# Loading the S5 state-matrix parameters as contiguous rows with a TensorE transpose, and splitting their dependency buffers

## The chip, the cores and the metric

The kernel runs on all 8 cores of one Trainium2 chip, the same program on each, with no traffic between cores. Each core takes one prompt of 2048 tokens and 16 of the 128 decode sequences. The metric is device time in microseconds of the slowest core.

## What is computed

One hybrid decoder layer on f32 inputs: a root-mean-square norm, one input projection to four groups of 512 channels, a gated causal convolution on three of them, an S5 state-space group on the fourth, an output projection, a SwiGLU feed-forward block of width 2816, and a final norm. The S5 group is what the change touches:

```python
def s5_group(u, h0_re, h0_im, lam_re, lam_im, log_dt, b_re, b_im, c_re, c_im, d_skip, w_glu, b_glu):
    ...
    lam = lax.complex(lam_re, lam_im)                 # 32 groups x 64 states
    dt = jnp.exp(log_dt)[:, None]                     # 32 values, one per group
    lam_bar = jnp.exp(lam * dt)
    b_bar = ((lam_bar - 1.0) / lam)[..., None] * b_mat
    ...
    _, h = lax.associative_scan(_ssm_combine, (a, bu), axis=1)
    y = einsum(c_mat, h).real + d_skip * uf
    z = gelu(y)
    out = z * sigmoid(z @ w_glu + b_glu)
```

The parameters lam_re and lam_im have 2048 values each. On the core they are wanted with 128 partitions (two groups of 64 states) and 16 columns. The 32 values of log_dt are wanted in the same shape, so that each value is repeated on 64 partitions.

## The kernel before

The program is a list of operations per engine, built by `Prog.emit` (called `E`). An operation names the buffers it reads and writes (`Buf`), and `emit` turns them into semaphore waits. Every engine runs its list strictly in order, and so do the two queues that issue transfers: SP (hardware-made descriptors, q1 in the profile) and POOL (software-made, q0). Some transfers share a channel made with `final=True`; a wait on such a channel waits until all transfers of the channel have landed.

The work has five blocks: first the decode tokens (block "s", 128 tokens), then four blocks of 512 prompt tokens. Block "s" also stages all weights from HBM, casts them to bf16 and writes them to scratch memory, which the four prompt blocks read.

Ahead of block "s" stands a start-up, in this order of emission:

- SP loads the decode tokens (`XB`, L226), then the norm gains `G1C`, `G2C`, `G3` (L252 to L254). `G1C` and `G2C` are fetched as 1024 single floats each.
- POOL makes the identity matrix and issues the small loads: `CW` (three), `DV`, `BG` (L256 to L259), then `LR` and `LI` (L260, L261; each fetched transposed, as 2048 single floats), then for each half `LDT` (L263; 1024 single floats, all out of the same 32-float array), `BR` (L266) and `BI` (L269). `LR`, `LI`, `LDT`, `BR` and `BI` share channel `ld` and buffer `b_par`. Then come 32 transfers into `CST`, a part of `SETUPT` (L288: 16 of `cr`, 16 of `ci`; channel `ldc`), and `CCN`, the tile `OSC` (L292).
- SP stages `WGLU` in four slices of 256 KB through three staging tiles `STG` (L308). ACT casts slices 1 and 3 (L314), DVE slices 2 and 4 (L316). The fourth slice waits for the staging tile that ACT's first cast frees, and the first loads of `w_in` wait for staging tiles behind it.
- PE transposes `CST` with eight matmuls (L582), which wait for all of `ldc`, and DVE copies each result (L585). PE transposes `OSC` (L613), DVE copies that (L618, `CCH`) and clears three tiles (L645 to L647). In DVE's list all this stands behind its two `WGLU` casts.
- Block "s" then starts with `rmsnorm_stats_all`, whose first operation is DVE's clearing of `SS` (L670). `prep_part1`, which uses `LR`, `LI` and `LDT`, comes after the first four projection tiles.

Of the kernel before, what the change touches and what calls it, by code (L numbers as in the profile page):

```python
# [10 lines left out]
AF = mybir.ActivationFunctionType  # L11
ALU = mybir.AluOpType
# [128 lines left out]
def build_nc():  # L141
# [13 lines left out]
    lamr_d = dt_in("lamr", [16, 128]).ap()  # L155
    lami_d = dt_in("lami", [16, 128]).ap()
    ldt_d = dt_in("ldt", [16, 2])
# [26 lines left out]
    with ExitStack() as st, nc.allow_non_contiguous_dma(reason="small param layouts"):  # L184
        P = Prog(nc, st)
        sb = lambda n, s, d=F32: st.enter_context(nc.sbuf_tensor(n, s, d))
        E = P.emit
# [7 lines left out]
        def next_bank(pin=False):  # L195
            while True:
                i = bank_i[0] % 8
                bank_i[0] += 1
                if i not in pinned:
                    break  # L200
            if pin:
                pinned.add(i)
            return banks[i], bbufs[i]
# [24 lines left out]
        ld = P.chan(final=True)  # L228
# [3 lines left out]
        identf = sb("identf", [128, 128]); b_identf = Buf("identf")  # L232
# [7 lines left out]
        G3 = sb("G3", [128, D]); G1C = sb("G1C", [128, 8]); G2C = sb("G2C", [128, 8])  # L240
        b_G = Buf("G")
        CW = sb("CW", [128, 4, 3]); DV = sb("DV", [128, 4]); BG = sb("BG", [128, 4])
        LR = sb("LR", [128, 16]); LI = sb("LI", [128, 16]); LDT = sb("LDT", [128, 16])
        BR = sb("BR", [128, 16, 16]); BI = sb("BI", [128, 16, 16])
        b_par = Buf("params")
        b_parm = Buf("params_m")
        b_cst = Buf("CST")
        b_tmp = Buf("ssm_tmp")
# [6 lines left out]
        for kk in range(3):  # L255
            E("pool", lambda e, kk=kk: e.dma_start(out=CW[:, :, kk], in_=bass.AP(convw_d, kk * 512, [[1, 128], [128, 4]])),  # L256
              writes=[b_parm], chan=ldm)
        E("pool", lambda e: e.dma_start(out=DV[:], in_=dsk_d.rearrange("(j p) -> p j", p=128)), writes=[b_parm], chan=ldm)
        E("pool", lambda e: e.dma_start(out=BG[:], in_=bglu_d.rearrange("(j p) -> p j", p=128)), writes=[b_parm], chan=ldm)  # L259
        E("pool", lambda e: e.dma_start(out=LR[:], in_=lamr_d.rearrange("a b -> b a")), writes=[b_par], chan=ld)  # L260
        E("pool", lambda e: e.dma_start(out=LI[:], in_=lami_d.rearrange("a b -> b a")), writes=[b_par], chan=ld)  # L261
        for ee in range(2):
            E("pool", lambda e, ee=ee: e.dma_start(out=LDT[ee * 64:(ee + 1) * 64, :],  # L263
                                                 in_=bass.AP(ldt_d, ee, [[0, 64], [2, 16]])),
              writes=[b_par], chan=ld)
            E("pool", lambda e, ee=ee: e.dma_start(out=BR[ee * 64:(ee + 1) * 64, :, :],  # L266
                                                 in_=bass.AP(br_d, ee * 1024, [[16, 64], [2048, 16], [1, 16]])),
              writes=[b_par], chan=ld)
            E("pool", lambda e, ee=ee: e.dma_start(out=BI[ee * 64:(ee + 1) * 64, :, :],  # L269
                                                 in_=bass.AP(bi_d, ee * 1024, [[16, 64], [2048, 16], [1, 16]])),  # L270
              writes=[b_par], chan=ld)

        b_ssm = Buf("ssmprep")
# [10 lines left out]
        for ri, cd in enumerate((cr_d, ci_d)):  # L284
            for j in range(4):
                for k in range(4):
                    pr = 4 * j + k
                    E("pool", lambda e, ri=ri, cd=cd, j=j, k=k, pr=pr: e.dma_start(  # L288
                        out=CST[k * 16:(k + 1) * 16, ri, j, :].rearrange("p (e q) -> p e q", e=2),
# [89 lines left out]

        def V(fn, eng="dve", extra=()):  # L380
            if deferred[0] is not None:
                deferred[0].append(lambda: E(eng, fn, reads=[b_ssm, b_par] + list(extra), writes=[b_ssm] + list(extra)))
            else:
                E(eng, fn, reads=[b_ssm, b_par] + list(extra), writes=[b_ssm] + list(extra))

        def tt(o, a, b, op, eng="dve", extra=()):
            V(lambda e: e.tensor_tensor(out=o, in0=a, in1=b, op=op), eng, extra)
# [7 lines left out]
        def act(o, a, func, scale=1.0, extra=()):  # L395
            V(lambda e: e.activation(out=o, in_=a, func=func, scale=scale), "act", extra)
# [22 lines left out]
            Vx(lambda e: e.tensor_tensor(out=di, in0=TC, in1=TD, op=ALU.add), [b_tmp], [b_dst])  # L419

        def prep_part1():
            act(DT[:], LDT[:], AF.Exp)
            tt(AA[:], LR[:], DT[:], ALU.mult)
            tt(TH[:], LI[:], DT[:], ALU.mult)
            act(MAG[:], AA[:], AF.Exp)
            range_reduce(T0[:], TH[:], 0.0, TY[:], TI[:], TF[:], TM[:])
            act(T1[:], T0[:], AF.Sin)
            range_reduce(T0[:], TH[:], 0.5 * PI, TY[:], TI[:], TF[:], TM[:])
            act(T2[:], T0[:], AF.Sin)
            tt(L1R[:], MAG[:], T2[:], ALU.mult)  # L430
            tt(L1I[:], MAG[:], T1[:], ALU.mult)
            ts(T0[:], L1R[:], -1.0, ALU.add)
            tt(T1[:], LR[:], LR[:], ALU.mult)
            tt(T2[:], LI[:], LI[:], ALU.mult)
            tt(T1[:], T1[:], T2[:], ALU.add)
            V(lambda e: e.reciprocal(out=T1[:], in_=T1[:]))
            tt(QR[:], T0[:], LR[:], ALU.mult)
            tt(T2[:], L1I[:], LI[:], ALU.mult)
            tt(QR[:], QR[:], T2[:], ALU.add)
            tt(QR[:], QR[:], T1[:], ALU.mult)  # L440
            tt(QI[:], L1I[:], LR[:], ALU.mult)
            tt(T2[:], T0[:], LI[:], ALU.mult)
            tt(QI[:], QI[:], T2[:], ALU.subtract)
            tt(QI[:], QI[:], T1[:], ALU.mult)
            bc = lambda t: t.unsqueeze(2).to_broadcast([128, 16, 16])
            x_ = [b_tmp]
            tt(U0, BR[:], bc(QR[:]), ALU.mult, extra=x_)
            tt(U1, BI[:], bc(QI[:]), ALU.mult, extra=x_)
            tt(BBR, U0, U1, ALU.subtract, extra=x_)
            tt(U0, BI[:], bc(QR[:]), ALU.mult, extra=x_)  # L450
            tt(U1, BR[:], bc(QI[:]), ALU.mult, extra=x_)
            tt(BBI, U0, U1, ALU.add, extra=x_)
            (r0, i0) = CHN[0]
            Vx(lambda e: e.memset(BDR, 0.0), [], [b_bd], "pool")
            Vx(lambda e: e.memset(NBDI, 0.0), [], [b_bd], "pool")
            Vx(lambda e: e.memset(r0, 0.0), [], [b_bl[0]], "pool")
            Vx(lambda e: e.memset(i0, 0.0), [], [b_bl[0]], "pool")
            for ci_ in range(2):
                Vx(lambda e, ci_=ci_: e.memset(CHN[1][ci_], 0.0), [], [b_bl[1]], "pool")
            for ee in range(2):  # L460
                ps_ = slice(ee * 64, (ee + 1) * 64)
                cs_ = slice(ee * 16, (ee + 1) * 16)
                Vx(lambda e, ps_=ps_, cs_=cs_: e.tensor_copy(out=BDR[ps_, :, cs_], in_=BBR[ps_, :, :]), [b_ssm], [b_bd])
                Vx(lambda e, ps_=ps_, cs_=cs_: e.tensor_copy(out=r0[ps_, :, cs_], in_=BBR[ps_, :, :]), [b_ssm], [b_bl[0]])
                Vx(lambda e, ps_=ps_, cs_=cs_: e.tensor_copy(out=i0[ps_, :, cs_], in_=BBI[ps_, :, :]), [b_ssm], [b_bl[0]])  # L465
                Vx(lambda e, ps_=ps_, cs_=cs_: e.tensor_scalar(out=NBDI[ps_, :, cs_], in0=BBI[ps_, :, :], scalar1=-1.0,
                                                               scalar2=None, op0=ALU.mult), [b_ssm], [b_bd])
            l1r = L1R[:].unsqueeze(2).to_broadcast([128, 16, 32])
            l1i = L1I[:].unsqueeze(2).to_broadcast([128, 16, 32])
            cur = 0  # L470
            for s in range(7, -1, -1):
                if s > 0:
                    cmul(CHN[1 - cur], CHN[cur], l1r, l1i, b_bl[1 - cur], b_bl[cur])
                for ri in range(2):
                    src = CHN[cur][ri]
                    b_, bbx = next_bank()
                    for j in range(4):
                        E("pe", lambda e, b_=b_, src=src, j=j: e.matmul(  # L478
                            b_[:, j * 128:(j + 1) * 128],
                            lhsT=src[:, 4 * j:4 * j + 4, :].rearrange("p k c -> p (k c)"),  # L480
                            rhs=identf[:, :], start=True, stop=True),
                          reads=[b_bl[cur], b_identf], writes=[bbx])
                    E("act", lambda e, b_=b_, s=s, ri=ri: e.copy(
                        out=BLT[:, :, s, ri, :], in_=b_[:, :].rearrange("p (j c) -> p j c", j=4)),
                      reads=[bbx, b_blt], writes=[b_blt])
                cur = 1 - cur
            V(lambda e: e.tensor_copy(out=L8R[:], in_=L1R[:]))
            V(lambda e: e.tensor_copy(out=L8I[:], in_=L1I[:]))
            for _ in range(3):
                tt(T0[:], L8R[:], L8R[:], ALU.mult)  # L490
                tt(T1[:], L8I[:], L8I[:], ALU.mult)
                tt(T2[:], L8R[:], L8I[:], ALU.mult)
                tt(L8R[:], T0[:], T1[:], ALU.subtract)
                ts(L8I[:], T2[:], 2.0, ALU.mult)
# [650 lines left out]
```

How the kernel before makes its waits and increments, by code:

```python
                def body(e):  # L120
                    for waits, fn, inc in self.ops[engname]:
                        for k, v in waits:
                            if k in self.final_chans:
                                v = self.final_chans[k].count
                            e.wait_ge(self.sem[k], v)
                        ins = fn(e)
                        if inc is not None:
                            ins.then_inc(self.sem[inc[0]], inc[1])
                    for en, ch in self.finals:
                        if en == engname and ch.count > 0:
                            e.wait_ge(self.sem[ch.key], ch.count)
```

## Time and profile before

| | us |
|---|---|
| median of 2 runs | 1574.45 (1569.56 and 1579.35) |
| the profiled execution | 1571.76 |
| its span, slowest core (core 5) | 1570.2 |
| spans of the eight cores | 1546.3 to 1570.2 |
| granted TensorE clock, mean of each core | 0.810 to 0.815 |

The span runs from the first to the last instruction of one core; the execution's own time lies 1.6 us above it. The rows below are of core 5. "Landing" is the time from a transfer's issue to its completion.

### The profile page before, as it was taken

Reading aid. Unit: us, or ns where it says so; the run is one execution under the profiler, and the core shown is the slowest. Engines: PE = TensorE matmul, PEld = TensorE weight load, DVE = VectorE, ACT = ScalarE, POOL = GpSimd, SP = SyncE. Lnnn points to the kernel's source line nnn. Section 1 sums busy time; section 2 is a strip of 40 time slices with the busy share of each in tenths; the row PEclk is TensorE's granted clock in tenths of the full one; section 3 lists DMA queues with packets and bytes.
Section 4 is the critical chain, followed back from the end, with each engine's and each line's share of the span. In section 5 each row is a group of like instructions: output and inputs, shape, how many; then the busy total and the mean of one; then the engine's idle time right before and its main releaser. Section 6 shows DMA issues by size and latency. Waiting matters only on the chain.

```text
span 1570.2 us, 23068 instructions; the slowest of 8 cores (1546.3 to 1570.2 us)
## 1 busy us (share of the span) xinstructions
PE 1035.2 (66%) x7740; PEld 530.6 (34%) x7740; DVE 510.7 (33%) x1071; ACT 390.1 (25%) x851; POOL 104.2 (7%) x187
## 2 busy tenths in 40 slices
PE   0336534244443274869897978898877898859992
PEld 0226324022210031543342643333543333523340
DVE  0155255245311136214423223532323531421112
ACT  0231533344421310341101342101332111131101
POOL 7010120200023100000000000000000000000000
PEclk9996556555555587969999978999988999979996
DMA  9401510688887422213345322345332344223442
GB/s 60 89 25 40 160 49 6 184 235 255 254 244 232 147 68 79 70 48 121 121 135 161 106 71 94 123 135 153 110 99 74 128 132 133 93 68 121 134 134 81
DMA packets 144387, 187.31 MB, mean 119 GB/s; under 512 B 13518, under 2 KB 106222, under 8 KB 144208
## 3 DMA queue, kind: packets, MB, share of 16 engines
q1 hardware_dynamic: 132800, 152.35, 33.6%
q0 software_dynamic: 11472, 33.49, 7.2%
q8 instruction: 65, 1.06, 0.3%
q14 instruction: 50, 0.41, 0.1%
HBM read 152.94 MB, written 32.85 MB: 118 GB/s over the span
## 4 chain that ended last, share of the span: by engine, by line
PE 39%; DMA 25%; DVE 15%; ACT 9%; issue 7%; POOL 2%; DVEq 1%; ACTq 0%; SPq 0%; POOLq 0%
PE bank L1013 13%; PE bank L1035 8%; DMA RGU<-wgu_s 5%; PE bank L747 4%; DMA STG<-wd 4%; PE bank L915 4%; PE bank L977 3%; ACT XN L672 3%; DMA STG<-wg 3%; DVE L2T L790 3%; DVE SETUPT L416 3%; DMA STG<-wu 2%; DMA RWIN<-win_s 2%; PE bank L691 2%; DMA RW<-wd_s 2%
## 5 line engine op out<-in xcount | busy, mean ns | idle before, releaser
L1013 PE MATMUL bank<-SETUPT,RGU 128*128 128x512 bf16 (+1 forms) x1760 | 394.0, 369 | 111.4 <-ACT RGU L320 37.4
L1013 PEld LDWEIGHTS bank<-SETUPT,RGU 128*128 128x128 bf16 x1760 | 171.7, 104 | 332.8 <-issue 190.4
L747 PE MATMUL bank<-XTO,RWIN 128*128 128x512 bf16 (+1 forms) x640 | 167.1, 391 | 90.7 <-DMA RWIN<-win_s 29.2
L1035 PE MATMUL bank<-RW,ARENA 128*128 128x512 bf16 x748 | 182.0, 391 | 54.5 <-ACT RW L314 27.3
L1019 DVE TENSOR_TENSOR ARENA<-bank,SETUPT 128x512 bf16<-128x512 f32 (+1 forms) x110 | 66.2, 609 | 205.0 <-PE bank L1013 174.6
L747 PEld LDWEIGHTS bank<-XTO,RWIN 128*128 128x128 bf16 x640 | 64.1, 106 | 192.0 <-issue 152.0
L1035 PEld LDWEIGHTS bank<-RW,ARENA 128*128 128x128 bf16 x748 | 69.3, 98 | 166.1 <-issue 107.2
L1017 ACT ACTIVATE SETUPT<-bank 128x512 f32<-128x512 f32 (+1 forms) x110 | 56.8, 527 | 150.2 <-PE bank L1013 145.4
L691 PE MATMUL bank<-identb,XN 128*128 128x128 bf16 x272 | 32.8, 295 | 79.8 <-DVE XN L684 65.1
L977 PE MATMUL bank<-RW,ARENA 128*128 128x512 bf16 x272 | 66.7, 391 | 24.4 <-DVE RW L316 13.7
L1057 POOL DMA_DIRECT2D yp<-SETUPT x16 | 9.2, 576 | 984.0 <-DVE SETUPT L1050 982.5
L320 ACT ACTIVATE RGU<-STG,G2C 128x128 bf16<-128x128 f32 x176 | 53.6, 387 | 63.6 <-DMA wgu_s<-RGU 42.6
L672 ACT ACTIVATE XN<-XB 128x1024 bf16<-128x1024 f32 x27 | 28.5, 1057 | 137.8 <-DVE SS L670 127.0
L915 PE MATMUL bank<-UB,KT 128*128 128x64 bf16 (+1 forms) x560 | 58.9, 277 | 0.0
L915 PEld LDWEIGHTS bank<-UB,KT 128*128 128x128 bf16 x560 | 55.9, 115 | 2.3
L815 ACT CAST ZB<-L2T 128x256 bf16<-128x256 f32 x32 | 13.1, 410 | 174.2 <-DVE L2T L813 172.8
L691 PEld LDWEIGHTS bank<-identb,XN 128*128 128x128 bf16 x272 | 25.1, 132 | 88.8 <-issue 88.8
L323 DVE TENSOR_TENSOR RGU<-STG,G2C 128x1024 bf16<-128x1024 f32 x22 | 26.9, 1225 | 74.0 <-DMA STG<-wu 74.0
L478 PE MATMUL bank<-identf,SETUPT 128*128 128x128 f32 x128 | 25.6, 382 | 35.0 <-DVE SETUPT L465 22.3
L977 PEld LDWEIGHTS bank<-RW,ARENA 128*128 128x128 bf16 x272 | 25.6, 98 | 64.5 <-issue 40.9
L672 ACT ACTIVATE XN<-STG 128x1024 bf16<-128x1024 f32 x18 | 19.0, 1057 | 113.1 <-DVE SS L670 112.0
L320 ACT ACTIVATE RWIN<-STG,G1C 128x128 bf16<-128x128 f32 x128 | 39.0, 388 | 18.6 <-DMA win_s<-RWIN 16.4
(220 smaller groups left out, 964.4 us busy)
## 6 DMA issues: line engine op xcount, KB each, us to landing
RGU<-wgu_s SPq DMA_DIRECT2D x88, 512.0 KB, 3.5
RW<-wd_s SPq DMA_DIRECT2D x176, 128.0 KB, 2.2
RWIN<-win_s SPq DMA_DIRECT2D x64, 256.0 KB, 2.7
STG<-wg SPq DMA_DIRECT2D x22, 512.0 KB, 7.5
STG<-wu SPq DMA_DIRECT2D x22, 512.0 KB, 6.4
wgu_s<-RGU POOLq DMA_DIRECT2D x22, 512.0 KB, 7.6
STG<-wd SPq DMA_DIRECT2D x44, 256.0 KB, 4.2
STG<-w_in SPq DMA_DIRECT2D x16, 512.0 KB, 5.1
```

The costliest lines, as they stand in the source:

```text
L320: E("act", lambda e, k=k: e.mul(out=dst_ap[:, k, :], in_=view[:, k, :], mul=gain[:, k:k + 1]), reads=rd, writes=([kbufs[k]] if kbufs is no ...
L416: Vx(lambda e, o_=o_, a_=a_, c_=c_: e.tensor_tensor(out=o_, in0=a_, in1=c_, op=ALU.mult), [b_src, b_ssm], [b_tmp])
L672: E("act", lambda e, t=t: e.activation(out=XN[:], in_=xt(t), func=AF.Square, accum_out=SS[:, colbase + t:colbase + t + 1]), reads=[bx[t], ...
L691: E("pe", lambda e, bk=bk, kk=kk, k=k: e.matmul(bk[:, kk * 128:(kk + 1) * 128], lhsT=XN[:, k * 128:(k + 1) * 128], rhs=identb[:, :], start ...
L747: E("pe", lambda e, bk=bk, wt=wt, k=k: e.matmul(bk[:, 0:NT], lhsT=wt[:, k, :], rhs=XTv[:, k, 0:NT], start=(k == 0), stop=(k == 7)), reads= ...
L790: mulop = lambda o, a_, b_, rd=(): L2(lambda e: e.tensor_tensor(out=o, in0=a_, in1=b_, op=ALU.mult), rd)
L915: E("pe", lambda e, bk=bk, j=j, tau=tau, s=s: e.matmul(bk[:, s:NT:8], lhsT=KT[:, j, tau, :], rhs=UB[:, j, s - tau:NT:8], start=False, stop ...
L977: E("pe", lambda e, bk=bk, wt=wt, k=k, t=t: e.matmul(bk[:, :], lhsT=MIX[:, k, t * 128:(t + 1) * 128], rhs=wt[:, :], start=(k == 0), stop=( ...
L1013: E("pe", lambda e, bk=bk, wt=wt, gi=gi, k=k: e.matmul(bk[:, 0:NT], lhsT=wt[:, gi, k, :], rhs=HT[:, k, 0:NT], start=(k == 0), stop=(k == 7 ...
L1017: E("act", lambda e, bg=bg, si=si: e.activation(out=SIL[si][:, 0:NT], in_=bg[:, 0:NT], func=AF.Silu), reads=[bbg], writes=[b_sil[si]])
L1019: E("dve", lambda e, bu=bu, si=si, f=f: e.tensor_tensor(out=ACT_[:, f * 512:f * 512 + NT], in0=bu[:, 0:NT], in1=SIL[si][:, 0:NT], op=ALU.m ...
L1035: E("pe", lambda e, bk=bk, wt=wt, f=f, t=t: e.matmul(bk[:, :], lhsT=ACT_[:, f * 512 + t * 128:f * 512 + (t + 1) * 128], rhs=wt[:, :], star ...
```

## The change

`LR` and `LI` become views of one tile `LRLI`. Their values are loaded by SP as two contiguous 16-row blocks into `PARN`, transposed by one PE matmul against the identity, and copied from PSUM by DVE. The two `LDT` loads move, in the same form, from POOL's queue to SP's, behind `PARN` and ahead of the `WGLU` slices. The one buffer `b_par` becomes `b_lr` (for `LRLI`), `b_ldt` (for `LDT`) and `b_par` (only `BR` and `BI`), each waited for where its data are first used. The PSUM bank counter advances by one more ahead of everything else.

```diff
-        LR = sb("LR", [128, 16]); LI = sb("LI", [128, 16]); LDT = sb("LDT", [128, 16])
+        LDT = sb("LDT", [128, 16])
...
-        E("pool", lambda e: e.dma_start(out=LR[:], in_=lamr_d.rearrange("a b -> b a")), writes=[b_par], chan=ld)
-        E("pool", lambda e: e.dma_start(out=LI[:], in_=lami_d.rearrange("a b -> b a")), writes=[b_par], chan=ld)
+        PARN = sb("PARN", [32, 128]); b_parn = Buf("PARN")
+        LRLI = sb("LRLI", [128, 32]); b_lr = Buf("LRLI")
+        LR = LRLI[:, 0:16]; LI = LRLI[:, 16:32]
+        b_ldt = Buf("LDT")
+        ldl = P.chan(final=True)
+        E("sp", lambda e: e.dma_start(out=PARN[0:16, :], in_=lamr_d), writes=[b_parn], chan=ldl)
+        E("sp", lambda e: e.dma_start(out=PARN[16:32, :], in_=lami_d), writes=[b_parn], chan=ldl)
+        ldt_ch = P.chan(final=True)
         for ee in range(2):
-            E("pool", lambda e, ee=ee: e.dma_start(out=LDT[ee * 64:(ee + 1) * 64, :],
-                                                 in_=bass.AP(ldt_d, ee, [[0, 64], [2, 16]])),
-              writes=[b_par], chan=ld)
+            E("sp", lambda e, ee=ee: e.dma_start(out=LDT[ee * 64:(ee + 1) * 64, :],
+                                               in_=bass.AP(ldt_d, ee, [[0, 64], [2, 16]])),
+              writes=[b_ldt], chan=ldt_ch)
+        bk_, bb_ = next_bank()
+        E("pe", lambda e: e.matmul(bk_[:, 0:32], lhsT=PARN[:, :], rhs=identf[0:32, 0:32], start=True, stop=True),
+          reads=[b_parn, b_identf], writes=[bb_])
+        E("dve", lambda e: e.tensor_copy(out=LRLI[:, :], in_=bk_[:, 0:32]), reads=[bb_], writes=[b_lr])
+        for ee in range(2):
             E("pool", lambda e, ee=ee: e.dma_start(out=BR[ee * 64:(ee + 1) * 64, :, :],
...
-                E(eng, fn, reads=[b_ssm, b_par] + list(extra), writes=[b_ssm] + list(extra))
+                E(eng, fn, reads=[b_ssm, b_lr] + list(extra), writes=[b_ssm] + list(extra))
...
-            act(DT[:], LDT[:], AF.Exp)
-            tt(AA[:], LR[:], DT[:], ALU.mult)
+            act(DT[:], LDT[:], AF.Exp, extra=[b_ldt])
+            tt(AA[:], LR, DT[:], ALU.mult)
...
-            x_ = [b_tmp]
+            x_ = [b_tmp, b_par]
             tt(U0, BR[:], bc(QR[:]), ALU.mult, extra=x_)
```

## Rows read from the trace of the kernel before

**Rows 1.** The page: its first line, and the engines' shares of the chain

```profile
span 1570.2 us, 23068 instructions; the slowest of 8 cores (1546.3 to 1570.2 us)
...
PE 39%; DMA 25%; DVE 15%; ACT 9%; issue 7%; POOL 2%; DVEq 1%; ACTq 0%; SPq 0%; POOLq 0%
```

**Rows 2.** Busy time by stretch: PE, PEld, DVE, ACT, POOL; then clock, DMA share, GB/s

```profile
0.00:51.00 51.00, 0.00 (x0) 0.00 (x0) 0.85 (x2) 2.52 (x3) 28.61 (x53) 1.00 0.91 82
51.00:63.00 12.00, 7.16 (x32) 6.97 (x32) 5.55 (x12) 0.00 (x0) 0.00 (x0) 1.00 0.04 12
63.00:143.00 80.00, 34.87 (x168) 27.85 (x168) 44.54 (x114) 27.24 (x70) 5.83 (x11) 0.90 0.10 32
```

**Rows 3.** The chain that ended last, 0 to 75 us: start, length, what

```profile
13.54 15.33 POOL SETUPT L288 x31
28.87 22.08 DMA SETUPT<-ci
...
51.20 3.65 PE bank L582 x16
54.85 3.53 PE bank L613 x16
```

**Rows 4.** Waits, 0 to 66 us: who waited for what, total us, times, longest

```profile
DVE WGLU L316 <- DMA STG<-wglu: 45.0, 2, 29.0
```

**Rows 5.** Timeline, 0 to 66 us: start, length, engine, line, operation, idle before

```profile
2.60 2.07 SPq L254 DMA_DIRECT2D G<-g  x1
4.71 13.29 SPq L308 DMA_DIRECT2D STG<-wglu  x4
...
6.35 1.16 POOL L260 DMA_DIRECT2D LR<-lamr  x1
7.50 1.15 POOL L261 DMA_DIRECT2D LI<-lami  x1
8.63 0.84 POOL L263 DMA_DIRECT2D LDT<-ldt  x1
...
11.07 0.85 POOL L263 DMA_DIRECT2D LDT<-ldt  x1
...
15.68 1.28 ACT L314 ACT_TABLE_LOAD   x1 [15.68 <-DMA STG<-wglu]
16.98 0.62 ACT L314 CAST WGLU<-STG 128x512 bf16<-128x512 f32 x1
...
45.45 0.43 DVE L316 CAST WGLU<-STG 128x512 bf16<-128x512 f32 x1 [16.00 <-DMA STG<-wglu]
...
51.97 0.22 DVE L585 COPY SETUPT<-bank 128x64 f32<-128x64 f32 x1 [6.09 <-PE bank L582]
...
58.47 0.29 DVE L618 COPY CCH<-bank 128x128 f32<-128x128 f32 x1 [3.23 <-PE bank L613]
...
63.13 0.06 DVE L670 MEMSET SS<- 128x4 f32 x1
```

**Rows 6.** Transfers issued from 0 to 30 us: count, size, median us to landing

```profile
XB<-xs SPq DMA_DIRECT2D x1, 512.0 KB, 3.8
G<-g SPq DMA_DIRECT2D x1, 512.0 KB, 8.4
...
LDT<-ldt POOLq DMA_DIRECT2D x2, 4.0 KB, 22.9
```

**Rows 7.** DMA queues, 4 to 7 us: packets, MB, share of 16 engines

```profile
q1 hardware_dynamic: 2097, 0.09, 44.7%
```

**Rows 8.** DMA queues, 13.5 to 17.2 us

```profile
q0 software_dynamic: 86, 0.01, 52.9%
```

**Rows 9.** DMA queues, 18.5 to 24.5 us

```profile
DMA packets 12, 0.00 MB, mean 1 GB/s; under 512 B 12, under 2 KB 12, under 8 KB 12
...
q0 software_dynamic: 12, 0.00, 80.6%
```

**Rows 10.** DMA queues, 17 to 36 us

```profile
q0 software_dynamic: 145, 0.15, 95.0%
```

**Rows 11.** DMA queues, 36 to 41 us

```profile
q0 software_dynamic: 652, 0.25, 40.3%
```

More of the change, by code:

```diff
@@ L381, in V @@
             if deferred[0] is not None:
-                deferred[0].append(lambda: E(eng, fn, reads=[b_ssm, b_par] + list(extra), writes=[b_ssm] + list(extra)))
+                deferred[0].append(lambda: E(eng, fn, reads=[b_ssm, b_lr] + list(extra), writes=[b_ssm] + list(extra)))
             else:
-                E(eng, fn, reads=[b_ssm, b_par] + list(extra), writes=[b_ssm] + list(extra))
+                E(eng, fn, reads=[b_ssm, b_lr] + list(extra), writes=[b_ssm] + list(extra))
         def tt(o, a, b, op, eng="dve", extra=()):
@@ L421, in prep_part1 @@
         def prep_part1():
-            act(DT[:], LDT[:], AF.Exp)
-            tt(AA[:], LR[:], DT[:], ALU.mult)
-            tt(TH[:], LI[:], DT[:], ALU.mult)
+            act(DT[:], LDT[:], AF.Exp, extra=[b_ldt])
+            tt(AA[:], LR, DT[:], ALU.mult)
+            tt(TH[:], LI, DT[:], ALU.mult)
             act(MAG[:], AA[:], AF.Exp)
@@ L432, in prep_part1 @@
             ts(T0[:], L1R[:], -1.0, ALU.add)
-            tt(T1[:], LR[:], LR[:], ALU.mult)
-            tt(T2[:], LI[:], LI[:], ALU.mult)
+            tt(T1[:], LR, LR, ALU.mult)
+            tt(T2[:], LI, LI, ALU.mult)
             tt(T1[:], T1[:], T2[:], ALU.add)
             V(lambda e: e.reciprocal(out=T1[:], in_=T1[:]))
-            tt(QR[:], T0[:], LR[:], ALU.mult)
-            tt(T2[:], L1I[:], LI[:], ALU.mult)
+            tt(QR[:], T0[:], LR, ALU.mult)
+            tt(T2[:], L1I[:], LI, ALU.mult)
             tt(QR[:], QR[:], T2[:], ALU.add)
             tt(QR[:], QR[:], T1[:], ALU.mult)
-            tt(QI[:], L1I[:], LR[:], ALU.mult)
-            tt(T2[:], T0[:], LI[:], ALU.mult)
+            tt(QI[:], L1I[:], LR, ALU.mult)
+            tt(T2[:], T0[:], LI, ALU.mult)
             tt(QI[:], QI[:], T2[:], ALU.subtract)
```

## The prediction

> **What bounds the kernel now.** I read the page first: the span is 1570.2 us, and the chain that ended last is mostly PE, DMA and DVE [rows 1]. Nothing in the change touches the matmuls of the prompt blocks, so I went to the stretches. In the first 51 us PE does nothing, DVE and ACT do 0.85 and 2.52 us, the DMA engines are 0.91 busy, and yet only 82 GB/s flow [rows 2]. From 51 to 63 us the DMA engines are nearly idle. So the start-up is bound by transfers, and by slow ones.
>
> The chain says which: POOL issues the 32 `CST` transfers until about 29 us, then PE waits 22.08 us for the last of `ci`; at 51.20 PE starts L582, then L613 [rows 3]. DVE follows and clears `SS` at 63.13, the first step of block "s" [rows 5]. A second wait, shorter, lies beside it: DVE cannot touch L585 before its fourth `WGLU` slice has come, cast at 45.45 [rows 4, 5]. When the first wait shrinks, this one is next.
>
> Why `ci` is late shows in the DMA queues. `LR`, `LI` and `LDT` are fetched float by float ahead of it. From 13.5 to 17.2 us 86 software packets start and take 52.9% of 16 engines x 3.7 us, or 0.36 us each [rows 8]. From 18.5 to 24.5 us only 12 packets start, all tiny, and take 80.6% of 16 x 6 us, or 6.4 us each [rows 9]. In the order of the queue the first group holds `LR` and `LI`, the second the first `LDT`; I read it so because `BR` and `BI` follow each `LDT` and faster packets follow each of two such stalls. All 1024 reads of one `LDT` fall in the same 128 bytes, those of `LR` do not. That the shared address makes the reads slow is inferred from these rows, not shown.
>
> **The change, part by part.**
>
> *`LR` and `LI` off POOL's queue.* POOL no longer spends 1.16 + 1.15 us issuing them, and with the two `LDT` (0.84 + 0.85 us) its later issues come 4.0 us earlier [rows 5]. The engines lose about the work of [rows 8], some 4 us.
>
> *Two `PARN` loads, one matmul, one copy.* 8 KB each in 512-byte rows, behind `G3` on SP. `G3` was issued at 2.60 and landed 8.4 us later, at 11.0 [rows 5, 6], so `PARN` lands at about 12. The matmul and the copy have no row of their own; L582 took 3.65 us for 16 records and L585 0.22 us for a copy [rows 3, 5], so under 0.5 us together. They stand first in PE's and DVE's lists, and PE is idle until 51 and DVE until 29: free, as long as `PARN` lands before the first `WGLU` cast of DVE. Without that cover they would add 0.5 us. Two more issues on SP cost under 1 us, hidden by the transfers already queued.
>
> *`LDT` moved past POOL's queue into SP's.* This is the large term. It leaves the path of `ci` and enters that of `WGLU`, which is queued behind it on SP; DVE's L585 copies, then L618 and the start of block "s", are queued behind the `WGLU` casts. What does `LDT` cost there? Lower bound: float-by-float loads on SP's queue started 2097 packets in 3.0 us [rows 7] (mostly `G1C` and `G2C`, 2048 floats), so 2 x 1024 floats could pass in 3 us. Upper bound: they stay as slow as on POOL's queue. From 17 to 36 us that queue took 95.0% x 19 = 18.0 us of every engine [rows 10]; from 36 to 41 us, with the second `BR` and `BI` and some of `cr`, 40.3% x 5 = 2.0 us [rows 11]. So both `LDT` are about 16 us of every engine, if all keep in step; in the trace the two stalls stretched from 17 to 41 us, 24 us in all. I take 16 us, since the reads themselves are unchanged and only their queue differs, and add 4 us for software packets that take turns with them (two times [rows 11]). `LDT` then runs from 11 to 31 us.
>
> The Trainium skill speaks here against the change: in "DMA: Bandwidth & Descriptors", section "Issuing engines are not separate DMA queues", it says that transfers issued from different engines run on the same 16 DMA engines and interleave, and that issuing elsewhere saves only issue time. By that alone moving `LDT` would bring nothing but POOL's 1.7 us. The share of 0.91 in [rows 2] agrees that the engines are what is full.
>
> *What is late next.* With `LDT` done at 31, the first `WGLU` slice lands at about 33: 1 us for 256 KB at the rate of `XB` (512 KB in 3.8 us with its fixed part [rows 6]) and 1 us for completion. ACT loads its table and casts, 1.28 + 0.62 [rows 5]: 34.9. Then SP issues the fourth slice; with 0.4 us and `XB`'s 3.8 us it lands at 39.1, and DVE has cast it at 39.5. `ci`, meanwhile: its last issue moves from 28.87 [rows 3] to 24.9, and with `XB`'s 3.8 us it lands at 28.7 at the earliest. So `ci` is no longer last; `WGLU` is, by some 10 us. PE's L582 is done by then, so DVE's first copy is at 39.5 instead of 51.97. L613 starts when that copy frees its bank and takes 3.5 us [rows 3], so `CCH` is at about 43.6 and `SS`, 4.66 us behind `CCH` as before (63.13 - 58.47 [rows 5]), at 48.2. Against 63.13 that is 14.9 us; with the 24 us that the stalls stretched to, in place of 16, it would be 6.9.
>
> *The buffers split.* `prep_part1` runs far behind 63 us, when all of `b_par` has long landed; the finer waits gain nothing, and would only count if `BR` or `BI` were late. The additional bank relabels all others by one. Both zero.
>
> *Behind 63 us.* Everything there waits on what came before it, so a start 14.9 us earlier moves it whole: 1571.8 - 14.9 = 1556.9. The two runs shown have a median 2.7 us above the profiled execution; from there it would be 1559.6. I say 1558.
>
> **The rivals.**
>
> *Cheap `LDT`.* On SP's queue the floats pass at the rate of [rows 7]. Then `LDT` ends at 14, the fourth slice is cast at 22.5, and `ci` at 28.7 is last again, set by POOL's issues: 51.2 - 28.7 = 22.5 us gained, 1549. For it: the hardware queue's floats were quick. Against: those floats lie at different addresses.
>
> *Conserved work.* The engines stay full with the same `LDT`, both queues wait for it, and whatever is last comes earlier only by the 4 us of `LR` and `LI`: 1568. (This is what the Trainium skill's rule above would make of the change.) For it: the share of 0.91. Against: from 36 us on the old path still had `BR`, `BI`, `cr` and `ci` to move, and these now move in `LDT`'s time.
>
> *`LDT` slower on SP's queue: slower than before.* There each float is a packet of its own (2097 packets [rows 7]), where the software queue takes many in one (12 packets in [rows 9]). If an engine waits out each read, its 128 floats (2 x 1024 / 16) cost more than the 16 / 128 = 0.125 us each taken above, and all of `WGLU` stands behind. The start is as late as now at (16 + 14.9) / 128 = 0.24 us for a float. At 0.30 it would be 7.5 us later: 1579. For it: the packets are single. Against: at [rows 7] an engine took 3.0 x 16 / 2097 = 0.023 us a float, so it does not wait out a read there.
>
> *The change does nothing.* If block "s" were held by something at a fixed time behind 63, the gain would vanish: 1572. No row shows such a thing, since the DMA engines are at 0.04 from 51 to 63 us [rows 2].
>
> **How the numbers follow.** `WGLU` behind a slow `LDT`, gain 7 to 19 us: 0.50, with a range of its own of 1553 to 1565. Cheap `LDT`, 19 to 24 us: 0.20. Conserved work or nothing, 0 to 7 us: 0.22. Slower: 0.08. The range runs from the cheap case with 3 us for the scatter of runs, 1546, to the no-gain case, 1573; it leaves out most of the slower case and a few percent below. A gain or loss over 2%, 31.5 us (about what a measurement of this kernel can tell from no change), would need more than the whole of what the start can give, 22.5 us; so faster by that 0.04, slower 0.03 (a float at 0.49 us), within 0.93.
>
> **What would show it.** In the profile of the changed kernel: `LR` and `LI` gone from POOL's issues, the last `ci` issued near 25 and landed near 29; a stretch near 11 to 31 us with thousands of tiny q1 packets and little throughput; L585 held back by DVE's wait for `WGLU` and not by PE; `SS` cleared near 48; from there the same distances. If `SS` stands near 40, `LDT` was cheap; near 59, the work was conserved; behind 63, single floats wait. The forecast is wrong if the gain at `SS` is not seen at the end.

## The result and the profile after

Over 43 runs of the changed kernel, beside 42 of the kernel before on the same chips, the ratio of the times is 0.9941, with a 95% interval of 0.9915 to 0.9966: about 9 us, 5 to 13, are gained. Executions in which one die ran at a lower TensorE clock are left out here and below, the ratio also leaves out those more than 1.5% above the fastest of their kernel, and the medians take in all. The forecast ratio, 1558 / 1574.45 = 0.990, lies outside. The median of all runs is 1574.4 us (before: 1579.44), 1.4 us above the end of the range.

The mark by which the start can be compared is DVE's clearing of `SS`, the first step of block "s". Its mean over the eight cores, from each core's timeline, is 62.3 us before (60.5 to 64.0) and 55.1 us after (52.0 to 57.5): 7.2 us. The mean span less this mark is 1494.5 us before and 1495.9 after, so all that lies behind moved whole, within 1.4 us. The gain lies at the start and is half of the 14.9 us forecast.

The rows of the changed kernel are of core 1, the slowest in its profile. The chain that ended last (start, length, what) still waits for `ci`:

```profile
24.98 20.48 DMA SETUPT<-ci
...
45.60 3.64 PE bank L593 x16
49.24 3.53 PE bank L624 x16
```

POOL's issues are 4 us earlier, as forecast (24.98 against 28.87 in [rows 3]), but the wait for the last of `ci` is almost as long as before, 20.48 us against 22.08. The timeline of the same core:

```profile
4.67 0.43 SPq L265 DMA_DIRECT2D PARN<-lamr  x1
...
5.61 1.41 SPq L269 DMA_DIRECT2D LDT<-ldt  x2
...
6.34 0.85 POOL L277 DMA_DIRECT2D BR<-br  x1
7.06 34.73 SPq L319 DMA_DIRECT2D STG<-wglu  x4
...
12.85 0.60 PE L273 MATMUL bank<-identf,PARN 32*128 32x32 f32 x2 [12.85 <-DMA PARN<-lami]
13.56 0.19 DVE L275 COPY LRLI<-bank 128x32 f32<-128x32 f32 x1 [13.56 <-PE bank L273]
...
39.47 1.28 ACT L325 ACT_TABLE_LOAD   x1 [39.47 <-DMA STG<-wglu]
...
46.01 0.43 DVE L327 CAST WGLU<-STG 128x512 bf16<-128x512 f32 x1 [2.78 <-DMA STG<-wglu]
46.36 0.22 DVE L596 COPY SETUPT<-bank 128x64 f32<-128x64 f32 x1
...
52.86 0.29 DVE L629 COPY CCH<-bank 128x128 f32<-128x128 f32 x1 [3.23 <-PE bank L624]
...
57.53 0.06 DVE L681 MEMSET SS<- 128x4 f32 x1
```

The transposed parameters are there at 13.75 us. Then PE, DVE and ACT do nothing for 26 us; the first `WGLU` slice lands at 39.47 where it landed at 15.68 before [rows 5]. What the DMA queues did meanwhile (packets, MB, share of 16 engines) from 13 to 21 us:

```profile
DMA packets 787, 0.00 MB, mean 0 GB/s; under 512 B 787, under 2 KB 787, under 8 KB 787
...
q1 hardware_dynamic: 786, 0.00, 4.3%
q0 software_dynamic: 1, 0.00, 0.0%
```

from 21 to 33 us, and from 33 to 43 us:

```profile
q0 software_dynamic: 53, 0.11, 9.6%
q1 hardware_dynamic: 1132, 0.00, 4.2%
```

```profile
q0 software_dynamic: 1129, 0.48, 61.8%
q1 hardware_dynamic: 602, 0.89, 35.4%
```

SP's queue brings single floats at 786 / 8 = 98 a microsecond, until 2048 are through at about 33 us. The software queue, whose `BR` had been issued at 6.34, starts one packet in these 8 us and 53 in the next 12. Only from 33 us on do `cr`, `ci` and `WGLU` move, all at once. The engines are busy for 4.3% by their records while nothing else gets through: here a low busy share does not mean that the engines are free.

### The profile page after: what moved, and what is told of

Same layout as the page of the kernel before. It is cut to its first block, busy times and chain, and to the rows that moved or that the text cites. A ratio compares the mean times of both kernels' runs of the same rounds, so it can differ in the third digit from the quotient of the medians.

```text
span 1558.3 us, 23075 instructions; the slowest of 8 cores (1540.8 to 1558.3 us)
## 1 busy us (share of the span) xinstructions
PE 1038.6 (67%) x7742; PEld 529.7 (34%) x7742; DVE 510.8 (33%) x1072; ACT 389.9 (25%) x851; POOL 99.9 (6%) x183
## 4 chain that ended last, share of the span: by engine, by line
PE 38%; DMA 24%; DVE 16%; ACT 9%; issue 8%; POOL 2%; DVEq 1%; ACTq 0%; SPq 0%; POOLq 0%
PE bank L1024 13%; PE bank L1046 9%; PE bank L758 4%; DMA STG<-wd 4%; PE bank L926 4%; DVE L2T L801 3%; DMA RGU<-wgu_s 3%; DMA wgu_s<-RGU 3%; DVE SETUPT L427 3%; ACT XN L683 3%; PE bank L988 3%; DMA win_s<-RWIN 2%; DMA STG<-wu 2%; DMA RW<-wd_s 2%; DMA RWIN<-win_s 2%
## 5 line engine op out<-in xcount | busy, mean ns | idle before, releaser
L1046 PE MATMUL bank<-RW,ARENA 128*128 128x512 bf16 x748 | 182.6, 391 | 51.7 <-ACT RW L325 24.4
```

The source lines that it names most:

```text
L1046: E("pe", lambda e, bk=bk, wt=wt, f=f, t=t: e.matmul(bk[:, :], lhsT=ACT_[:, f * 512 + t * 128:f * 512 + (t + 1) * 128], rhs=wt[:, :], star ...
```

## The experiments

My theory after the result (A): what holds the start is the repetition. The 2048 reads of `LDT` all go to one 128-byte stretch of HBM and are served one after another, about 0.010 us each, whichever queue issues them, and while they wait the 16 engines hardly serve another queue. Rivals: single floats are slow wherever they lie (C); or only the place in the queue matters (B). Wherever `SS` is given as one number below, it is the mean over the cores, or over the cores named, of one profiled execution.

**The two halves of the change, each alone.** `rows_only`, against the changed kernel:

```diff
-            E("sp", lambda e, ee=ee: e.dma_start(out=LDT[...], in_=bass.AP(ldt_d, ee, [[0, 64], [2, 16]])), ...
+            E("pool", lambda e, ee=ee: e.dma_start(out=LDT[...], in_=bass.AP(ldt_d, ee, [[0, 64], [2, 16]])), ...
             E("pool", ... BR ...)
```

> Only the first half of the change: LR and LI come as rows through PE, LDT stays on POOL's queue in its old place. The mark is the start of block s, DVE's clearing of SS: mean over the cores 62.3 us before, 55.1 us with the whole change. Theory A (reads of the same 128 bytes are served one after another at about 10 ns, whichever queue issues them, and the 16 engines serve nothing else meanwhile): only the 4 us of LR and LI go, so SS near 58, and the two stalls of LDT remain on the software queue. Rival B (what costs is that LDT stands ahead of cr and ci on POOL's queue, not the reads): SS at 58 too. Rival C (all single-float loads cost the same for a float): LR and LI are 4096 of 6144 floats, so two thirds of the stall go and SS is near 45.

`SS` at 56.6 (55.6 to 58.2): `LR` and `LI` as rows bring 5.7 us by themselves, some more than the 4 expected. C, which wanted 45, falls: two thirds of the floats are gone, and less than a tenth of the start.

`ldt_only` keeps `LR` and `LI` as they were and moves only `LDT`:

```diff
+        E("pool", lambda e: e.dma_start(out=LR, in_=lamr_d.rearrange("a b -> b a")), ...)
+        E("pool", lambda e: e.dma_start(out=LI, in_=lami_d.rearrange("a b -> b a")), ...)
-        E("sp", ... PARN[0:16, :] ...); E("sp", ... PARN[16:32, :] ...); E("pe", ...); E("dve", ...)
```

> Only the second half: LDT on SP's queue, LR and LI float by float on POOL's as before. Theory A: LDT still takes about 21 us from about 11 us on, and the software queue now moves LR and LI (4 us) behind it, so SS near 59 (55.1 + 4). Rival B: cr and ci wait for LR and LI alone, so ci lands near 33 and SS is near 46.

Six cores: `SS` at 57.5 to 59.8, mean 58.9, as A has it; B's 46 falls. Cores 4 and 5, though, stood at 77.1 and 77.7. Nobody had expected that; see below.

**The address alone.** `ldt_distinct` (`LDT` is read from `b_re`, so it holds other values):

```diff
-                                               in_=bass.AP(ldt_d, ee, [[0, 64], [2, 16]])),
+                                               in_=bass.AP(br_d, ee * 1024, [[16, 64], [2048, 16]])),
```

> As the changed kernel, but LDT's 2048 floats are read from 2048 different addresses (of b_re, 64 bytes apart), so log_dt and all that hangs on it is another number; sizes, queue and order are unchanged. Theory A (the shared address is what is slow): LDT passes in about 3 us instead of 21, ci lands at 28 to 30, bound by POOL's issues, and SS is near 40. Rival C (single floats on SP's queue are slow, wherever they lie, or keep the software queue from its turn): LDT still takes about 20 us and SS is near 55.

`SS` at 40.6 (38.8 to 42.3): 14.5 us earlier than with the same loads, in the same queue, at one address. From 11 to 16 us on core 7, and the chain's wait for `ci`:

```profile
DMA packets 1218, 0.14 MB, mean 29 GB/s; under 512 B 1173, under 2 KB 1186, under 8 KB 1218
...
q0 software_dynamic: 89, 0.13, 77.9%
q1 hardware_dynamic: 1129, 0.02, 13.9%
```

```profile
24.98 3.39 DMA SETUPT<-ci
...
28.50 3.65 PE bank L593 x16
```

Now the queues do take turns: 89 software packets start beside 1129 of SP's queue, and `ci` lands 3.39 us after its issue, in place of 20.48. So the address is the cause, both of the slow floats and of the software queue's hold. Where the hold sits, in the DMA engines or in the memory behind them, was not measured.

`ldt_spread16` reads 32 addresses, 4 or 8 KB apart, 64 times each:

```diff
+                                               in_=bass.AP(br_d, ee * 1024, [[0, 64], [2048, 16]])),
```

> As the changed kernel, but LDT's 32 values are read from 32 addresses of b_re that lie 4 or 8 KB apart, each still read 64 times; log_dt is another number. If the slow thing is one 128-byte stretch that serves one read at a time, 16 addresses in use at once share the load and LDT takes 3 to 8 us, SS 40 to 44. If it is the repetition of a read, or if the engines move in step from address to address, it stays at 15 to 21 us, SS 50 to 55.

Between the two forecasts: the mean is 46.4, but the cores go from 40.1 to 52.9, three of them at 40 to 42 and four at 49 to 53. So spreading helps on some cores and not on others; whether the others moved in step, or their addresses met in the memory, stays open.

**How many reads.** `ldt_half` lets the second load read distinct addresses, `ldt_double` issues both loads twice:

```diff
+                                               in_=bass.AP(ldt_d, ee, ...) if ee == 0 else bass.AP(br_d, ...)),   # ldt_half
```
```diff
+        for ee in range(2):
+            E("sp", ... out=LDT2[ee * 64:(ee + 1) * 64, :], in_=bass.AP(ldt_d, ee, [[0, 64], [2, 16]]) ...)      # ldt_double
```

> As the changed kernel, but the second of the two LDT loads reads 1024 different addresses of b_re in place of log_dt's one 128-byte stretch; half of log_dt is another number. If each repeated read costs the same (2048 of them took 20 to 21 us, 0.010 us each), 1024 fewer free 10 us, less 1.5 us for the distinct reads: SS near 46 to 47 where it was 55.1. If the hold comes from a load of this kind being there at all, SS stays near 55.

> As the changed kernel, with both LDT loads issued twice (the second pair into a tile of its own). Each repeated read at 0.010 us: SS 20 us later than 55.1, near 75, and the end 20 us later than the changed kernel's, near 1580 in an undisturbed execution. A second point: in two profiles the two cores that share a memory stack took 20 us each longer than the other six, at half the rate of reads. If such pairs share one server of reads, a pair that collides is 35 to 40 us behind the other cores here, where it was 14 to 20, and that in some executions and not in others.

With half the reads six cores have `SS` at 43.4 to 50.4, mean 47.2 (cores 2 and 3 stood at 57.6 and 56.9; see below); with twice the reads all eight at 70.0 to 73.4, mean 71.4. From 1024 to 2048 reads 7.9 us, from 2048 to 4096 16.3 us: 0.008 us a read, somewhat under the 0.010 expected. In the doubled kernel PE had `ci` at 48 us in the mean, ahead of the end of the reads (91 small packets a microsecond still came on core 3 from 48 to 51 us), so the software queue is held back but not shut out; `WGLU`, behind the floats on their own queue, was last there. The end: ratio to the kernel before 1.0043 (0.9989 to 1.0096).

**Do the queues take turns?** `ldt_behind_wglu` keeps `LDT` on SP's queue, behind the four slices, so that only the software queue meets it:

```diff
         for k in range(4):
             stage_cast(WGLU[:, k, :], wglu_d[k * 128:(k + 1) * 128, :], None, [b_wglu])
+        for ee in range(2):
+            E("sp", ... LDT ...)
```

> The changed kernel with the two LDT loads still on SP's queue, but behind the four WGLU slices, so that only the software queue (BR, BI, cr, ci) meets them. My forecast's step (software packets take turns with the single floats): WGLU cast by about 22, ci near 30, SS near 42. Rival (while the repeated reads are waiting, the engines serve no other queue): ci comes only behind LDT, which runs from about 17 to 37, so ci near 42 to 46 and SS near 55.

`WGLU` was cast by 25.7 us in the mean, but PE had `ci` at 44.7 to 48.8 on six cores, and `SS` stood at 58.2 on these. The step of my forecast falls. Cores 4 and 5 were late again, at 74.4 and 77.5. From 27 to 36 us, core 4 and then core 6:

```profile
core 4 of [0, 1, 2, 3, 4, 5, 6, 7], span 1567.1 us
...
q1 hardware_dynamic: 478, 0.00, 2.3%
q0 software_dynamic: 2, 0.00, 0.0%
```

```profile
core 6 of [0, 1, 2, 3, 4, 5, 6, 7], span 1558.4 us
...
q1 hardware_dynamic: 952, 0.00, 4.7%
q0 software_dynamic: 36, 0.01, 0.5%
```

952 / 9 = 106 floats a microsecond on core 6, 478 / 9 = 53 on core 4: half, and 477 packets on core 5.

**Out of the way, or gone.** `ldt_last` leaves the loads as they are but issues them last on POOL's queue:

```diff
         E("pool", lambda e: e.dma_start(out=CCN[:], in_=cc), writes=[b_osc], chan=ldm)
+        for ee in range(2):
+            E("pool", ... LDT ...)
```

> The changed kernel with its two LDT loads unchanged in form, but on POOL's queue behind everything of the start-up. Theory A: the same 20 us of repeated reads now run from about 27 to 48 us with only later loads behind them; LDT is first used near 65. SS near 41, and the end gains as much as with the values spread on the chip, ratio near 0.986, unless the first w_in loads are held up by the reads: then block s starts at 41 but its first projection tile is late, and 5 to 10 us are given back.

`SS` at 42.8, ratio 0.9883 (0.9834 to 0.9932). Little of the start is given back in the profiled execution: behind `SS` lie 1496.9 us in the mean, where the changed kernel has 1495.9. On its slowest core, core 0, the loads land 17.5 us after their issue, and `DT` is computed at 67.50. The hold is there all the same: from 34 to 42 us only 31 packets start on that core, all on the software queue, while a load of `w_in` issued between 26 and 30 us takes 21.5 us to land. There little waits for the queues at that time.

`ldt_onchip` loads the 32 values once and spreads them on the chip:

```diff
+        E("sp", lambda e: e.dma_start(out=PL[32:48, :], in_=bass.AP(ldt_d, 0, [[2, 16], [1, 2]])), ...)
+        E("dve", lambda e: e.tensor_copy(out=PARN[32:48, :].rearrange("p (e q) -> p e q", e=2),
+                                         in_=PL[32:48, :].unsqueeze(2).to_broadcast([16, 2, 64])), ...)
+        E("pe", lambda e: e.matmul(bk_[:, 0:48], lhsT=PARN[:, :], rhs=identf[0:48, 0:48], ...)
+        LDT = LRLI[:, 32:48]
```

> The changed kernel without the repeated reads: the 32 values of log_dt are loaded once (16 rows of 2), DVE spreads each over 64 columns, and the same PE matmul transposes them together with lam_re and lam_im. Theory A (the repeated reads of one 128-byte stretch are what holds the start): ci lands at 28 to 29, bound by POOL's issues, block s starts (SS cleared) at 40 to 41 as with the distinct addresses, 22 us ahead of before, and the end follows: a ratio to before near 0.986. Rival (a gain at the start is lost behind it): SS near 40, but the ratio stays near 0.994, that of the change.

`SS` at 42.7 (41.3 to 44.0), ratio 0.9858 (0.9818 to 0.9898): as A has it, if 2 us later. The chain:

```profile
9.64 15.52 POOL SETUPT L298 x31
25.16 6.77 DMA SETUPT<-ci
...
32.06 3.64 PE bank L592 x16
```

POOL's 32 issues are now the longest piece. `ldt_onchip_cst16` merges them into 16:

```diff
-                    E("pool", ... out=CST[k*16:(k+1)*16, ri, j, :] ..., in_=bass.AP(cd, 2 * pr * 1024, [[64, 16], [1024, 2], [1, 64]]) ...)
+                    E("pool", ... out=CST[k*16:(k+1)*16, ri, :, ee*64:(ee+1)*64], in_=bass.AP(cd, (2*k+ee) * 1024, [[64, 16], [8192, 4], [1, 64]]) ...)
```

> As the run before, and the 32 loads of cr and ci on POOL's queue are merged into 16 (four blocks of 16 rows in each instead of two halves of one). If POOL's issues at 0.5 us each are what is late next, the last ci is issued 8 us earlier and lands at 20 to 22; then the fourth WGLU slice (cast at 24 to 32 us with distinct addresses) bounds, and SS is at 35 to 38, the ratio near 0.983. If the rows on the DMA engines bound, SS stays at 40.

```profile
9.62 7.55 POOL SETUPT L297 x15
17.16 6.87 DMA SETUPT<-ci
...
24.16 3.64 PE bank L591 x16
```

`SS` at 36.5, ratio 0.9815 (0.9773 to 0.9858), median 1544.64 us: faster than both kernels. PE starts on `ci` at 24.4 in the mean, and DVE has cast the fourth `WGLU` slice at 26.2. On seven cores `SS` still follows PE's start, by 11.9 us, so `ci` is last; but `WGLU` alone would hold `SS` at about 34.8 (DVE's first copy at 26.1, and 8.7 behind it as in `ldt_double`), so a gain of more than 2 us would need both.

**The buffers alone.** `split_only` has the separate buffers and channels, with all loads in their old form and place (shown against the kernel before):

```diff
+        E("pool", ... out=LR, in_=lamr_d.rearrange("a b -> b a") ..., writes=[b_lr], chan=ldl)
+        E("pool", ... LDT ..., writes=[b_ldt], chan=ldt_ch)
-                E(eng, fn, reads=[b_ssm, b_par] + list(extra), ...
+                E(eng, fn, reads=[b_ssm, b_lr] + list(extra), ...
```

> Only the third part of the change: the buffers and channels of LR, LI, LDT and of BR, BI are separate, all loads in the form and place they had before. My forecast's step: no gain, SS near 62.3 and the first use of LDT, LR and LI as far behind SS as before. Rival: a finer wait lets prep_part1 start earlier, the distance from SS to the first EXP shrinks.

`SS` at 62.6 against 62.3, and `DT` 23.5 us behind it against 23.4 before, means of the eight cores: no gain, as forecast.

## Why the forecast was wrong, step by step

- *What bounds the kernel.* Right: the start-up, by slow float loads, and `LDT` among them. That the shared address is what makes them slow, only inferred then, is now shown by `ldt_distinct`.
- *`LR` and `LI` off POOL's queue, 4 us.* Right in kind; alone, with `LDT` left in its place, they bring 5.7.
- *`PARN`, matmul and copy for nothing.* Right: done at 13.75 us, with PE and DVE idle from then until 45.6 and 42.8.
- *`LDT` for 16 us, plus 4 for the software packets, from 11 to 31.* It ran from 12 to about 33. The term was mis-sized: not 16 us of reads but 2048 / 106 = 19 to 2048 / 98 = 21, with no software packets among them to speak of. I had taken the time that the packets held an engine [rows 10, 11]; what limits is the one stretch that is read, not the engines (`ldt_distinct`).
- *Software packets take turns with the floats, so `ci` lands at 28.7.* This is the step that failed. `ci` was there at 45.5 on core 1 (PE's start: 43.1 in the mean), because the software queue started one packet from 13 to 21 us and moved in numbers only from 33 on. `ldt_behind_wglu` shows the hold with `WGLU` out of the way; `ldt_distinct`, that it comes with the address and not with SP's queue. In the kernel before the sign was there: from 18.5 to 24.5 us only 12 packets started, all on the software queue [rows 9], though of the `WGLU` slices issued on SP's queue from 4.71 on only the first had landed, at 15.68 [rows 5], and the second came at 29.0 [rows 4]. It was the same hold, the other way round.
- *`WGLU` is late next, cast at 39.5, and it alone then holds the start.* It was cast by 45.3 in the mean. Of these 6 us 2 come from the longer reads, and the rest from the backlog of the software queue, which from 33 to 43 us took 61.8% of the engines beside it. But `WGLU` was not last. DVE's first copy did wait for its cast, but DVE had caught up before PE was through with L624: on seven cores `SS` stands 11.9 us behind PE's start on `ci` (12.3 on core 5), as on all cores before the change; so the gain of 7.2 us is that of PE's start, from 50.3 to 43.1, and the 2.4 us that an earlier L624 should have saved are not there. Had `ci` come at 28.7, `WGLU` would have held `SS` at about 53.9: DVE's first copy at 45.2, and 8.7 behind it as in the forecast and in `ldt_double`, where `WGLU` is last (62.7 and 71.4). So of the 6.9 us between the forecast's 48.2 and 55.1, 5.7 are `WGLU`'s and 1.2 are `ci`'s; all but the 2 of the longer reads go back to the step above. (The gain of 7.2 is 7.7 short of 14.9; the other 0.8 is that core 5, from which the forecast started, stood at 63.1 and the mean at 62.3.)
- *Splitting the buffers, nothing.* Right by `split_only`.
- *Behind 63 us all moves whole.* Right: 1494.5 and 1495.9 us.

Of the rivals, "conserved work" (both queues wait for `LDT`, only `LR` and `LI` bring something) came nearest: the rows alone bring 5.7 of the 7.2 us. The Trainium skill's sentence in "DMA: Bandwidth & Descriptors", section "Issuing engines are not separate DMA queues", that issuing from another engine saves only issue time, agrees with these runs in the main for `LDT`: moving it brought 7.2 - 5.7 = 1.5 us on top of the rows, near the 1.7 of POOL's issues, and 62.3 - 58.9 = 3.4 alone, twice that. That transfers of different engines interleave, as it also says, did not hold while the repeated reads waited (one software packet beside 786). "`LDT` slower on SP's queue" did not come true: 21 us for 128 floats of an engine is 0.16 us each, under its 0.24.

The absolute time has a second cause, which no part of the forecast had. In the profiles of `ldt_only`, `ldt_behind_wglu` and `ldt_half` two neighbouring cores (4 and 5 twice, 2 and 3 once) read at half the rate and started up to 19 us later than the other six. The runs without a profile have the same mark. Take, for each execution whose spans are on record, the mean span of each pair of cores (0 and 1, 2 and 3, and so on) less the median of the eight; the mark of 9 us was chosen from these runs. Of 37 such runs of the changed kernel 18 have a pair more than 9 us above, and take 1569 to 1589 us; the other 19 take 1556 to 1567. Of 8 runs of `ldt_double`, three have a pair at 32 to 34 us, near the 35 to 40 expected, and one at 16. Of 11 runs of the four kernels without repeated reads of one stretch (`ldt_distinct`, `ldt_spread16`, `ldt_onchip`, `ldt_onchip_cst16`) none has a pair over 9; of 24 of the kernel before, which reads the same stretch through the software queue, six have, and of 4 of `ldt_last` one, at 26. So the forecast of 1558 was near the runs without such a pair: the 19 have a median of 1561.75, and the 18 of the kernel before 1571.1. With the pairs the median of the 37 is 1567.1, inside the range. The 1574.4 of all 43 is higher still by what is left out here; the kernel before has 1579.44 in the same way, 5.0 us above the two runs from which the forecast started. That the two cores' stretches meet in one part of the memory that they share is the reading that fits the halved rate; whether they met, and where, was not measured.

## What to carry to other kernels

A load that repeats a few bytes over partitions can be priced by its number of reads from one place (here 0.008 to 0.010 us each) and not by its bytes, and moving it to another queue moves the hold along; load the values once and spread them on the chip. When a transfer is late, ask what the other queue did in the same stretch: if it stood still too, the two do not take turns, whatever their busy shares say. A kernel whose median moves by more than its clean runs do may have a few cores that get in each other's way: look at the spans by pairs.

## What the runs showed of the hardware

- Reads of one 128-byte stretch on one core's SP queue were served at 98 to 106 a microsecond in the stretches shown; with single floats at distinct addresses 2097 packets started in 3 us [rows 7].
- Two neighbouring cores sometimes read at 53 a microsecond each, 106 together, and were 10 to 19 us late, in some executions and not in others of the same kernel.
- While such reads wait, the other queue hardly starts a packet (1 in 8 us), and the records show the engines busy for 4.3%; when the reads came in larger software packets, the same wait showed as 80.6% [rows 9].
